# The last six weight chunks, each brought by two transfers of 120 and of 8 partitions

### What is the reference?

```python
xn = rms_norm(x, norm_mix)                      # x: (1, 256, 2048)
proj = xn @ w_in                                # mLSTM q k v o if, MoBA q k v, two gates
h_a = mlstm_chunkwise(...)                      # 4 heads, normalised, times sigmoid(oa)
h_b = moba_attention(rms(q), rms(k), v)         # 8 heads
merged = sigmoid(g_a) * (h_a @ w_branch_a) + sigmoid(g_b) * (h_b @ w_branch_b)
x = x + merged @ w_out
hn = rms_norm(x, norm_mlp)
x = x + square(relu(hn @ w_up)) @ w_down        # w_up 2048 x 8192, w_down 8192 x 2048
```

### What does the change do?

The last six chunks are each loaded by two transfers, one of partitions 0 to 119 and one of partitions 120 to 127, and the last chunk, whose two column halves already came separately, by four. Both transfers of a chunk raise the same semaphore, so TensorE waits for 16 more on it. A transfer of 120 partitions is carried by fifteen DMA engines, and one of 8 partitions by eight. The order of the chunks, the buffers and the matmuls stay as they are.

```diff
+SPARED = 6
+MOST = 120
...
-                if c < N_CHUNKS - 1:
+                if c < N_CHUNKS - SPARED:
                     sp.dma_start(ring[:, c % RING, :], src).then_inc(landed[c % RING], 16)
+                elif c < N_CHUNKS - 1:
+                    sp.dma_start(ring[0:MOST, c % RING, :], src[0:MOST, :]).then_inc(landed[c % RING], 16)
+                    sp.dma_start(ring[MOST:P, c % RING, :], src[MOST:P, :]).then_inc(landed[c % RING], 16)
                 else:
-                    sp.dma_start(ring[:, c % RING, 0:TAIL], src[:, 0:TAIL]).then_inc(landed[c % RING], 16)
-                    sp.dma_start(ring[:, c % RING, TAIL:CHUNK], src[:, TAIL:CHUNK]).then_inc(tail_landed, 16)
+                    sp.dma_start(ring[0:MOST, c % RING, 0:TAIL], src[0:MOST, 0:TAIL]).then_inc(landed[c % RING], 16)
+                    sp.dma_start(ring[MOST:P, c % RING, 0:TAIL], src[MOST:P, 0:TAIL]).then_inc(landed[c % RING], 16)
+                    sp.dma_start(ring[0:MOST, c % RING, TAIL:CHUNK], src[0:MOST, TAIL:CHUNK]).then_inc(tail_landed, 16)
+                    sp.dma_start(ring[MOST:P, c % RING, TAIL:CHUNK], src[MOST:P, TAIL:CHUNK]).then_inc(tail_landed, 16)
...
             def chunk(c):
 
-                pe.wait_ge(landed[c % RING], 16 * (c // RING) + 16)
+                pe.wait_ge(landed[c % RING], 16 * (c // RING) + (16 if c < N_CHUNKS - SPARED else 32))
                 return ring[:, c % RING, :]
...
                         if c0 + i == N_CHUNKS - 1 and t > 0:
-                            pe.wait_ge(tail_landed, 16)
+                            pe.wait_ge(tail_landed, 32)
```

### What does the profiler show before the change?

One profiled execution on the slowest core, in us unless ns is written; L12 is line 12 of the kernel. 1 busy time (PEld: TensorE's weight loads), 2 busy tenths in 40 slices (PEclk: granted clock), 3 DMA queues, 4 the chain that ended last, 5 costly groups with the idle time before them and its releaser, 6 DMA issues.

```text
span 673.2 us, 6901 instructions; the slowest of 8 cores (663.5 to 673.2 us)
## 1 busy us (share of the span) xinstructions
PE 506.8 (75%) x2686; PEld 243.1 (36%) x2686; DVE 93.5 (14%) x178; ACT 90.1 (13%) x193; POOL 8.9 (1%) x22
## 2 busy tenths in 40 slices
PE   6999999997979889665666666666756656666556
PEld 4756847633928466121222112112212212211112
DVE  4814314340201010000000000000000000000000
ACT  2635425350102011000000000000000000000000
POOL 0010000000000000000000000000000000000000
PEclk9999999999999999999989999999899999999999
DMA  8999999999999999999999999999999999999991
GB/s 248 337 336 341 331 339 342 342 344 336 333 344 343 342 340 329 339 340 347 344 331 345 336 346 341 339 341 334 339 349 340 343 336 336 342 336 346 335 306 53
DMA packets 31791, 221.66 MB, mean 329 GB/s; under 512 B 3472, under 2 KB 3728, under 8 KB 5264
## 3 DMA queue, kind: packets, MB, share of 16 engines
q1 hardware_dynamic: 31760, 221.23, 96.7%
HBM read 220.95 MB, written 0.26 MB: 329 GB/s over the span
## 4 chain that ended last, share of the span: by engine, by line
SPq 57%; PE 20%; DMA 20%; issue 2%; DVE 1%; ACT 1%; DVEq 0%; ACTq 0%
SPq L271 56%; DMA ring<-w_front 14%; PE ps L736 6%; DMA ring<-w_back 5%; PE ps L747 3%; PE ps L751 3%; PE ps L750 3%; PE ps L899 1%; PE ps L900 1%; PE ps L901 1%; DMA x_rows<-x_rows_in 1%; PE ps L768 1%; PE ps L812 1%; SPq L277 0%; SPq L268 0%
## 5 line engine op out<-in xcount | busy, mean ns | idle before, releaser
L736 PE MATMUL ps<-ring,x_rows 128*64 128x512 f32 x768 | 188.8, 610 | 107.4 <-DMA ring<-w_back 86.2
L736 PEld LDWEIGHTS ps<-ring,x_rows 128*64 128x64 f32 x768 | 55.8, 137 | 231.6 <-issue 231.6
L736 PE MATMUL ps<-ring,y 128*64 128x128 f32 (+2 forms) x640 | 90.2, 426 | 34.4 <-DMA ring<-w_back 34.4
L736 PE MATMUL ps<-ring,xT_own 128*64 128x512 f32 (+1 forms) x448 | 93.8, 565 | 13.7 <-DMA ring<-w_front 13.7
L736 PEld LDWEIGHTS ps<-ring,y 128*64 128x64 f32 x640 | 41.4, 136 | 82.1 <-issue 77.3
L736 PEld LDWEIGHTS ps<-ring,xT_own 128*64 128x64 f32 x448 | 31.6, 137 | 71.6 <-issue 69.1
L747 PE MATMUL ps<-w_parts,xh 128*128 128x512 f32 x96 | 39.0, 406 | 4.5 <-DVE w_parts L504 4.5
L750 PE MATMUL ps<-w_parts,xh 128*128 128x512 f32 x96 | 38.2, 398 | 0.0
L751 PE MATMUL ps<-w_parts,xl 128*128 128x512 f32 x96 | 38.1, 397 | 0.0
L504 DVE TENSOR_TENSOR w_parts<-ring,w_parts 128x512 fp32r<-128x512 f32 x48 | 31.8, 689 | 29.1 <-ACT w_parts L363 29.0
L363 ACT ACTIVATE w_parts<-ring 128x512 fp32r<-128x512 f32 x48 | 28.6, 630 | 29.3 <-PE ps L751 17.3
(11 more groups left out here) (149 smaller groups left out, 250.1 us busy)
## 6 DMA issues: line engine op xcount, KB each, us to landing
ring<-w_back SPq DMA_DIRECT2D x111, 1024.0 KB, 34.0
ring<-w_front SPq DMA_DIRECT2D x96, 1024.0 KB, 33.4
x_rows<-x_rows_in SPq DMA_DIRECT2D x4, 512.0 KB, 11.1
ring<-w_back SPq DMA_DIRECT2D x2, 512.0 KB, 29.5
x_rows<-x_own_in SPq DMA_DIRECT2D x1, 512.0 KB, 32.0
out_part<-early SPq DMA_DIRECT2D x1, 256.0 KB, 2.1
early<-pos_in SPq DMA_DIRECT2D x1, 128.0 KB, 7.6
small<-small_in SPq DMA_DIRECT2D x1, 92.5 KB, 2.5
```

Of the source, the lines that this page charges most:

```text
L736: done = pe.matmul(dst(h), feat(k, h), w[:, a:a + width], start=k == 0, stop=k == k_end - 1)
```

### How long did it take before?

| what | before |
|---|---|
| device time, median of 3 runs | 682.79 us (680.18 to 684.48) |
| span of the profiled execution, slowest core (core 5) | 673.2 us |
| spans of the eight cores | 663.5 to 673.2 us |
| TensorE busy | 506.8 us, 75% |
| DMA queue of the loads | 31760 packets, 221.23 MB, 96.7% of 16 engines' span |
| mean rate over the span | 329 GB/s |
| transfers of full chunks, issue to landing | 33.4 and 34.0 us (median) |

### What happened to the run time?

Slower: a run takes 1.8% more time than it did.

The changed kernel takes 693.92 us (median of 4 runs, 690.19 to 694.32) against 681.48 us of the kernel before (4 runs, 678.72 to 684.48): 1.018 times as long, 95% interval 1.0142 to 1.0217. It is 12.4 us slower. The profiled execution of the kernel before has a span of 673.2 us, 5.5 us and more under each of its four times, where that of the changed kernel has 688.7 us, 1.5 us under its own time. So stretches of the two profiles are compared here, and not their spans.

What follows compares the result with a forecast made beforehand. The prediction took the weight stream and its straggling DMA engines to set the end; 1.7 us less, of which 1.9 us or nothing is given back, summed to a gain of 0 to 2 us: 681.5 us, range 677.0 to 685.0.

Steps and rivals of the forecast that it cites:

- What bounds the kernel: At the end, the weight stream: sixteen DMA engines do not finish together; two of sixteen still work to 664 us, then one.
- the transfer that released TensorE at 666.2 us: On the slowest core, taken as the last chunk's transfer; 3.67 us of matmuls, the addition and the store follow.
- shares of 64 KB: One engine's part of a chunk; at 26.5 GB/s it takes 2.47 us; six, 384 KB or 14.8 us, leave the spared engine.
- the extra rows of 8 KB: Eight engines get one row more per chunk, 48 KB in all: 1.9 us at 26.5 GB/s, 2.3 us at 21.
- The gain from sparing one engine: If the spared engine ends last, the end falls to the second straggler, 664.5 instead of 666.2 us; gain 0 to 2 us.
- The strongest way to a slower kernel: The spared engine is not last and the last is one of the eight: end 1.9 us later, 684.7 us.
- Seven more transfers, counted as nothing: Seven more transfers issued by a queue some 30 us ahead; nothing counted for them.

### Why was the prediction wrong?

The forecast was 681.5 us, within 1% of the kernel before; the changed kernel took 693.92 us, 12.4 us more than the 681.48 us beside it.

**The main cause.** In transfers of 120 partitions each busy engine moves two thirds of what it moves in transfers of 128: 213 GB/s in all at a DMA share of 0.95, against 342 GB/s at 1.00 in the full stream and 285 at 0.98 near its end. With those transfers alone, the ones of 8 partitions left out, the kernel took 686.03 us against 674.09 us, 11.9 us more, as much as the change cost (12.4 us). Six chunks, 6.3 MB, take 28.0 us at 225 GB/s and 18.5 us at 340, an estimated 9.5 us more. All six lie on the path that sets the end, since the weight stream does.

**What bounds the kernel: right.** The forecast said that the weight stream sets the end and that a few engines finish behind the rest. Both stand in the profile after. One detail was misread: the transfer that released TensorE at 666.2 us was that of the next-to-last chunk. The last matmuls are two chunks in one run, 16 records, so the last chunk landed while they ran.

**The step that failed.** The forecast moved shares of 64 KB from one engine to others and gave each share the rates of the trace before: 26.5 GB/s for a lone engine, 21 GB/s in a full stream. It took the rate to be a property of the engine, and counted nothing for the new shape of the transfers. The rate is one of the engines together, and it hangs on how many partitions a transfer has. In the changed kernel, between 650 and 660 us, each engine moved 13 to 15 GB/s. Two transfers of 64 partitions a chunk, which use all sixteen engines, gave 210 to 234 GB/s and 10.4 us more, so it isn't the fifteen engines either. Missing from the sum was a term of some 10 us (an estimate of 9.5 from the rates, 11.9 measured with the transfers of 120 partitions alone), where the extra rows of 8 KB had been given 1.9 us.

**The gain from sparing one engine: didn't come.** The forecast counted 0 to 2 us, if the spared engine is the one that ends last. In the run without the 8-partition transfers one engine has nothing to do with the last six chunks, and still one moves 25 GB/s at the end, with a chunk every 2.4 to 2.8 us. So there is a straggler among the fifteen. Whether the spared one was another, as the share of two engines before would allow, was not tried.

The Trainium skill, page "DMA: Bandwidth & Descriptors", section "Latency and other measured facts", lists engines 7 and 15 as usually slower than the others; its best guess at the reason it calls specific to transfers issued by GpSimd, and the loads here are issued by SyncE. The two engines still at work from 660 to 664 us before (a share of 0.13), and the straggler among the fifteen, would fit two slow engines of which one is spared, but no run shows an engine's number, nor the reason.

**The strongest way to a slower kernel: the right side, for a wrong reason.** The forecast gave 684.7 us for it, from 48 KB more on an engine that comes last. The time was 693.92 us, and without any of these 48 KB the kernel was still 11.9 us slower.

**Seven more transfers, counted as nothing: right.** With the last six chunks in column halves of all 128 partitions, as many transfers, the kernel took 673.80 us against 674.09.

**Where in the chip it happens: open.** Reading the rows 9 KB apart in place of 8 left the kernel with 120 and 8 partitions slow (683.77 us against 672.18), and reading them 16 KB apart left the 128-partition transfers fast (670.49 against 670.32). So it is not these spacings in HBM. That speaks for the way into SBUF, but no run shows it.

### What carries over to other kernels?

A load that runs at the limit of the DMA engines should keep all 128 partitions in each transfer; to make it finer, split it by columns, which cost nothing here, and not by partitions, which cost 1.2 to 1.8% of the kernel for six chunks of 208, with 16, 64 or 120 partitions a transfer. Before shares of work are moved between engines, ask whether their rate survives the move: a DMA share of 1.00 says that the engines are busy, and only the GB/s beside it says what they get done. When one engine is to be relieved, first show which one is late.

### What did the runs show of the hardware that was not expected?

- On the slowest cores, sixteen busy DMA engines moved 342 GB/s with 128 partitions a transfer (285 from 650 to 655 us, near the end), and 210 to 236 GB/s with 64 or 16, from the same rows in HBM. With 120 partitions, on fifteen engines, it was 206 to 244 GB/s. A lone engine moved 24 to 27 GB/s in every kernel. Over all eight cores, from 650 to 655 us, it was 284 to 307 GB/s before, 304 to 353 with column halves and 266 to 303 with the rows 16 KB apart, against 175 to 215 in the changed kernel, 208 to 241 with the 120 partitions alone, 221 to 287 with 64 and 221 to 269 with 16; a few cores reach into the other group.
- The effect hardly grows as the transfers get narrower: eight transfers of 16 partitions (1.0116) were not slower than two of 64 (1.0146), at 225 to 236 GB/s against 210 to 234. An estimate by four paths of 26.5 GB/s, 106 GB/s, gave less than half of that.
- Transfers reach back in time: in the changed kernel TensorE was held up from four chunks before the first changed one (4.8 us from one chunk to the next, where it was 3.3). The likely reason, argued and not shown, is that the fast engines were already at work on the changed chunks.
